# A decoder layer's output projection: the low parts of the weights made by an adding transfer within SBUF

## The chip, the cores and the metric

The kernel runs on one core of a Trainium2 chip. The metric is the device time of one execution in microseconds; the median of several executions is compared. The profile is of one execution more, and its own time is given beside its span.

## What is computed

One post-norm decoder layer for 256 tokens of width 2048: a wide input projection, dilated-window attention and a causal pooling mixer in parallel, gated and merged, then the output projection, the residual and a layer norm. The change touches the output projection alone:

```python
merged = g_attn * (y_attn @ w_proj_attn) + g_pool * (y_pool @ w_proj_pool)   # 256 x 2048
out = merged @ w_out                                                        # w_out: 2048 x 2048, float32
return layer_norm(DEEPNORM_ALPHA * x + out, ln_gamma, ln_beta)
```

## The kernel before

All weights come as 161 chunks of 128 x 2048 float32 (1 MiB), in the order in which TensorE uses them. Float32 products are made from two rounded parts: a weight `w` is split into `hi` (w rounded to the matmul's type, float32r) and `lo` = w - hi, an activation likewise, and three products hi x hi, hi x lo, lo x hi are summed in PSUM (`product`, L328 to L330).

A ring of `RING` = 3 slots holds each chunk three times: `w_raw` (as loaded), `w_hi` and `w_lo`. Chunk n uses slot n % 3. Four engines pass a chunk on:

- SyncE loads `w_raw` of chunk n + 3 as soon as the low part of chunk n is made (L302 in a loop, L307 for the last chunks: it waits on `lo_split`). It issues in chunk order, and after the last chunk the eight stores of the output.
- ScalarE copies `w_raw` to `w_hi` in two halves (`hi_part`, L576), as soon as the chunk has landed and TensorE has finished the chunk that had the slot before (`split_hi`, L578: it waits on `chunk_done` of chunk n - 3; `AHEAD` = 2 chunks ahead of TensorE).
- VectorE subtracts, `w_lo` = `w_raw` - `w_hi`, half by half (`lo_part`, L725), counting `lo_split` up by 2 for a chunk.
- TensorE waits on `lo_split` for the half that it needs next (L538, L547 in the output projection).

Chunks 0 to 96 are the first stage (eight heads and the pooling map), 97 to 144 the second (gates and the merge), and 145 (`C_FIRST`) to 160 the output projection. There a chunk holds four k-tiles of 512 output columns, four chunks make one block of 512 columns, and four blocks the 2048. For the first twelve chunks TensorE does both token tiles of a chunk, 24 matmuls of 128 x 512 (L531 to L541). The last four chunks are done for token tile 0 first (L543 to L549, 12 matmuls a chunk), then for token tile 1 in two halves of 256 columns (L551 to L558), so that the first tile's norm runs beside the second tile's matmuls. The last chunk's parts lie in tiles of their own (`last_hi`, `last_lo`), as its slot is still held.

On ScalarE, the split of chunk e of this stage (145 + e) stands in the loop at L680 and the one at L683 (e = 2 to 14), the last chunk at L688; the first two were split in the stage before. On VectorE, the subtractions stand at L993, and between them, at the end of each block, the residual is added from PSUM (`add_rows`), with the norm's statistics and the product with gamma. At the start of the stage ScalarE issues four loads for the tail (gamma, beta, the norm's rows; L675 to L678). GpSimd has no work in this kernel.

Of the kernel before, what the change touches and what calls it, by code (L numbers as in the profile page):

```python
# [24 lines left out]
ALU = mybir.AluOpType  # L25
ACT = mybir.ActivationFunctionType
# [21 lines left out]
OT = D_MODEL // P  # L48
# [3 lines left out]
RING = 3  # L52
AHEAD = 2
# [14 lines left out]
C_FIRST = B_FIRST + B_STEPS * B_CHUNKS  # L68
CHUNKS = C_FIRST + OT
# [34 lines left out]
def layer_kernel(nc, first_d, x_d, stream_d, bias_d, scale_d, gamma_d, rows_d, row_kind_d, ident_d, mask_d,  # L104
                 coef_d, inv_d, beta_d, out_d):
    with ExitStack() as ctx:
        def sem(name):
            return ctx.enter_context(nc.semaphore(name))
# [108 lines left out]
        x_lo_done = sem("x_lo_done")  # L217
        hi_split = sem("hi_split")
        lo_split = sem("lo_split")
        chunk_done = sem("chunk_done")  # L220
        act_evac = sem("act_evac")
        tanh_done = sem("tanh_done")
# [39 lines left out]
        block = ctx.enter_context(nc.Block())  # L262
# [4 lines left out]
        def piece_raw(q):  # L267

            return first_raw[:, PIECES[q][0] * PIECE_COLS:PIECES[q][1] * PIECE_COLS]
# [5 lines left out]
        def piece_w(q):  # L275
            before, upto = PIECES[q]
            return piece_raw(q)[:, (upto - before) * SEQ:(upto - before) * PIECE_COLS].rearrange(
                "p (n c) -> p n c", n=ABREAST)

        def landed(eng, n, j, i, per):  # L280

            eng.wait_ge(raw_landed[(n + j) % RING], 16 * ((n + j) // RING) + i * (16 * per // RING))


        @block.sync
        def _(sp):
            def load(slot, chunk):
                sp.dma_start(w_raw[:, slot, :], stream_d[chunk, :, :]).then_inc(raw_landed[slot], 16)

            for q, (before, upto) in enumerate(PIECES):  # L290
                lies = slice(P * before * PIECE_COLS, P * upto * PIECE_COLS)
                sp.dma_start(piece_raw(q), first_d[lies].rearrange("(p c) -> p c", p=P)).then_inc(piece_landed[q], 16)
            for slot in range(RING):
                load(slot, RING + slot)
            for dst, src in ((mask[:, :], mask_d), (ident[:, :], ident_d), (coef[:, :], coef_d),
                             (gate_bias[:, :], bias_d), (pool_scale[:, :], scale_d), (inv[:, :, :], inv_d)):
                sp.dma_start(dst, src).then_inc(consts_landed, 16)
            whole = (CHUNKS - RING) // RING
            with sp.Fori(1, whole) as i:
                for j in range(RING):  # L300

                    sp.wait_ge(lo_split, i * (2 * RING) + 2 * (j + 1))  # L302
                    sp.dma_start(w_raw[:, j, :],
                                 stream_d[bass.ds(i * RING + (RING + j), 1), :, :]
                                 .rearrange("a p n -> (a p) n")).then_inc(raw_landed[j], 16)
            for n in range(RING * (whole + 1), CHUNKS):
                sp.wait_ge(lo_split, 2 * (n - RING + 1))  # L307
                load(n % RING, n)

            for n in range(TT * BLOCKS):  # L310

                sp.wait_ge(out_ready, n + 1)
                t, cols = n // BLOCKS, slice(n % BLOCKS * BLOCK, (n % BLOCKS + 1) * BLOCK)
                sp.dma_start(out_d[t, :, cols], res[:, t, cols]).then_inc(out_landed, 16)
            sp.wait_ge(out_landed, 16 * TT * BLOCKS)
# [3 lines left out]
        def _(pe):  # L319
# [163 lines left out]
            slot = POOL_MAP % RING  # L483
# [34 lines left out]
            def out_products(n, kk, t):  # L518

                c, k = (n - C_FIRST) // BLOCK_CHUNKS, (n - C_FIRST) % BLOCK_CHUNKS * BLOCK_KT + kk  # L520
                cols, tokens = slice(kk * BLOCK, (kk + 1) * BLOCK), slice(t * P, (t + 1) * P)
                if k == 0 and c >= 2:

                    pe.wait_ge(rows_added, TT * (c - 2) + t + 1)
                return product(block_sum(c, t)[:, :], merged[:, k, 0, tokens], merged[:, k, 1, tokens],
                               out_weights(n, 0)[:, cols], out_weights(n, 1)[:, cols], k == 0, k == KT - 1)
# [4 lines left out]
            for n in range(C_FIRST, CHUNKS - BLOCK_CHUNKS):  # L531
                if n == C_FIRST + BLOCK_CHUNKS - 1:

                    pe.wait_ge(merged_split, OT)
                for kk in range(BLOCK_KT):
                    if kk % 2 == 0:

                        pe.wait_ge(lo_split, 2 * n + kk // 2 + 1)  # L538
                    for t in range(TT):
                        done = out_products(n, kk, t)  # L540
                done.then_inc(chunk_done, 1)  # L541

            for n in range(CHUNKS - BLOCK_CHUNKS, CHUNKS):  # L543
                for kk in range(BLOCK_KT):
                    if kk % 2 == 0:

                        pe.wait_ge(lo_split, 2 * n + kk // 2 + 1)  # L547
                    done = out_products(n, kk, 0)
            done.then_inc(first_rows_done, 1)  # L549

            for h in range(2):  # L551
                pe.wait_ge(rows_added, (TT + 2, TT * 3)[h])
                for k in range(KT):
                    n, kk = CHUNKS - BLOCK_CHUNKS + k // BLOCK_KT, k % BLOCK_KT
# [16 lines left out]
        def _(act):  # L571
            activation = nc.scalar.activation

            def hi_part(slot, half):
                cols = slice(half * HALF * P, (half + 1) * HALF * P)
                activation(w_hi[:, slot, cols], w_raw[:, slot, cols], ACT.Copy).then_inc(hi_split, 1)  # L576

            def split_hi(n, j, i, per):  # L578
                landed(act, n, j, i, per)
                if n or j >= RING or per:  # L580

                    act.wait_ge(chunk_done, FROM + n + j - AHEAD + i * per)
                for half in range(2):
                    hi_part((n + j) % RING, half)

            def correction(n, j, i, per, pair=False, apart=False):

                act.wait_ge(chunk_done, FROM + n + j + 1 + i * per)
                if pair:

                    act.wait_ge(proj_free, FROM + banked(n, j) - 2 + i * banked_per(n))
                    activation(corr_pair[:, :, :], proj_pair[:, :, SEQ:2 * SEQ], ACT.Copy).then_inc(act_evac, 1)
                else:
                    b = (n + j) % 2
                    source = attn_ps[:, SEQ:2 * SEQ] if apart else proj_ps[:, b, SEQ:2 * SEQ]
                    activation(corr[:, b, :], source, ACT.Copy).then_inc(act_evac, 1)  # L596

                act.wait_ge(proj_free, FROM + banked(n, j) + i * banked_per(n))
# [64 lines left out]
            with act.Fori(0, B_STEPS) as i:  # L663
                for j in range(B_CHUNKS):
                    split_hi(B_FIRST, j + AHEAD, i, B_CHUNKS)
                    correction(B_FIRST, j, i, B_CHUNKS, pair=j % 3 == 2)
                    if j % 3 < 2:
# [4 lines left out]
                                   scale=0.5).then_inc(tanh_done, 1)  # L672
# [6 lines left out]
            whole = (OT - AHEAD) // RING  # L679
            with act.Fori(0, whole) as i:  # L680
                for j in range(RING):
                    split_hi(C_FIRST, j + AHEAD, i, RING)
            for e in range(whole * RING + AHEAD, OT - 1):  # L683
                split_hi(C_FIRST, e, 0, 0)
            landed(act, CHUNKS - 1, 0, 0, 0)
            for half in range(2):
                cols = slice(half * HALF * P, (half + 1) * HALF * P)
# [6 lines left out]
                activation(rstd[:, t:t + 1], mv[:, t, 2:3], ACT.Sqrt).then_inc(std_ready, 1)  # L694
            act.wait_ge(row_turned, 1)
            activation(shift_rows[0:ROWS, 1, :], value_ps[0:ROWS, 0:P], ACT.Copy).then_inc(shift_rows_ready, 1)


        @block.vector
        def _(dve):  # L700
# [27 lines left out]
            def split_lo(n, j, i, per):  # L728
                slot = (n + j) % RING
                for half in range(2):  # L730

                    dve.wait_ge(hi_split, 2 * (n + j) + half + 1 + i * (2 * per))
                    lo_part(slot, half)
# [255 lines left out]

            chain.link(nc.vector.memset(shift_parts[:, :, :], 1.0))  # L990
            for e in range(OT - 1):
                if e + AHEAD < OT - 1:
                    split_lo(C_FIRST, e + AHEAD, 0, 0)  # L993
                if e + AHEAD == OT - 1:
                    for half in range(2):
                        cols = slice(half * HALF * P, (half + 1) * HALF * P)
                        dve.wait_ge(hi_split, 2 * (CHUNKS - 1) + half + 1)
                        tt(last_lo[:, cols], w_raw[:, (CHUNKS - 1) % RING, cols], last_hi[:, cols].bitcast(F32),
                           ALU.subtract).then_inc(lo_split, 1)
                if e % BLOCK_CHUNKS == BLOCK_CHUNKS - 1:  # L1000
                    c = e // BLOCK_CHUNKS

                    dve.wait_ge(chunk_done, FROM + C_FIRST + e + 1)

                    dve.wait_ge(tail_landed, 16 * 5)
                    for t in range(TT):
                        add_rows(c, t)
                    for t in range(TT):
                        statistics(c, t)
                    chain.ready()  # L1010
                    for t in range(TT):
                        times_gamma(c, t)
                    if c == 0:
                        split_rows()
# [128 lines left out]
```

## Time and profile before

| | us |
|---|---|
| median of 2 runs | 953.16 (953.0 to 953.33) |
| time of the profiled execution | 952.73 |
| its span, first to last instruction | 951.0 |
| TensorE busy | 940.2 |
| VectorE busy | 638.2 |
| ScalarE busy | 422.9 |
| GpSimd busy | 0.2 |

Times in the profile are microseconds from the span's start. PE is TensorE's matmuls, PEld its weight loads, DVE VectorE, ACT ScalarE, POOL GpSimd, SP SyncE; a q behind a name is that engine's instruction queue (there the issue of a transfer is shown). Busy time is a share of each engine's own span, and matmuls overlap each other, so the start of one to the start of the next (233 ns for 512 columns) tells more than the length of one. The output projection lies between 852.5 and 942.3 us; what follows is the norm of the second token tile and the stores.

### The profile page before, as it was taken

Reading aid. Unit: us, or ns where it says so; the run is one execution under the profiler, and the core shown is the slowest. Engines: PE = TensorE matmul, PEld = TensorE weight load, DVE = VectorE, ACT = ScalarE, POOL = GpSimd, SP = SyncE. Lnnn points to the kernel's source line nnn. Section 1 sums busy time; section 2 is a strip of 40 time slices with the busy share of each in tenths; the row PEclk is TensorE's granted clock in tenths of the full one; section 3 lists DMA queues with packets and bytes.
Section 4 is the critical chain, followed back from the end, with each engine's and each line's share of the span. In section 5 each row is a group of like instructions: output and inputs, shape, how many; then the busy total and the mean of one; then the engine's idle time right before and its main releaser. Section 6 shows DMA issues by size and latency. Waiting matters only on the chain.

```text
span 951.0 us, 15052 instructions
## 1 busy us (share of the span) xinstructions
PE 940.2 (99%) x5388; PEld 836.1 (88%) x5388; DVE 638.2 (67%) x1004; ACT 422.9 (44%) x594; POOL 0.2 (0%) x4
## 2 busy tenths in 40 slices
PE   8999999999999999999999999999999999999996
PEld 7898998998998998998998999888888888888886
DVE  6767567567567567567567568666666666566866
ACT  6454354354354354354354355544445444443340
POOL 0000000000000000000000000000000000000000
PEclk9999999999999999999999999999999999999999
DMA  9645544544544544545544546555455554557432
GB/s 366 243 175 177 182 173 177 181 172 176 183 170 176 188 164 176 191 162 179 193 157 178 198 155 237 211 184 207 176 180 196 182 192 176 190 200 274 177 133 89
DMA packets 26680, 178.30 MB, mean 187 GB/s; under 512 B 3359, under 2 KB 3615, under 8 KB 6047
## 3 DMA queue, kind: packets, MB, share of 16 engines
q1 hardware_dynamic: 26208, 173.79, 50.0%
q10 hardware_dynamic: 452, 4.24, 1.1%
q8 instruction: 14, 0.23, 0.1%
q14 instruction: 6, 0.05, 0.0%
HBM read 175.92 MB, written 2.10 MB: 187 GB/s over the span
## 4 chain that ended last, share of the span: by engine, by line
PE 97%; DVE 1%; DMA 1%; ACT 0%; SPq 0%; issue 0%; DVEq 0%
PE proj_ps L334 40%; PE proj_ps L335 20%; PE attn_ps L334 6%; PE attn_ps L328 4%; PE attn_ps L330 4%; PE attn_ps L329 4%; PE attn_ps L335 3%; PE value_ps L328 3%; PE value_ps L330 3%; PE value_ps L329 3%; PE mixed_ps L328 1%; PE mixed_ps L330 1%; PE mixed_ps L329 1%; PE mixed_ps L449 1%; DMA first_raw<-in_first 1%; PE attn_ps L410 1%
## 5 line engine op out<-in xcount | busy, mean ns | idle before, releaser
L334 PE MATMUL proj_ps<-xt,w_hi 128*128 128x512 f32 x1648 | 578.2, 396 | 1.8 <-DVE w_lo L750 1.6
L335 PE MATMUL proj_ps<-xt,w_lo 128*128 128x256 f32 x1648 | 459.2, 279 | 0.0
L725 DVE TENSOR_TENSOR w_lo<-w_raw,w_hi 128x1024 fp32r<-128x1024 f32 x314 | 369.2, 1220 | 72.0 <-ACT w_hi L576 70.7
L334 PEld LDWEIGHTS proj_ps<-xt,w_hi 128*128 128x128 f32 x1648 | 309.7, 188 | 75.5 <-issue 1.8
L576 ACT ACTIVATE w_hi<-w_raw 128x1024 fp32r<-128x1024 f32 x314 | 314.1, 1051 | 43.4 <-PE mixed_ps L330 26.4
L335 PEld LDWEIGHTS proj_ps<-xt,w_lo 128*128 128x128 f32 x1648 | 310.6, 188 | 0.1
L596 ACT ACTIVATE corr<-proj_ps 128x256 f32<-128x256 f32 x103 | 39.6, 384 | 290.8 <-PE proj_ps L335 290.8
L739 DVE TENSOR_TENSOR qk_f<-proj_ps,corr 128x256 f32<-128x256 f32 x47 | 19.9, 424 | 77.7 <-ACT corr L596 77.7
L334 PE MATMUL attn_ps<-ya,w_hi 128*128 128x512 f32 x128 | 45.3, 394 | 0.0
L334 PE MATMUL attn_ps<-yp,w_hi 128*128 128x512 f32 x128 | 45.1, 392 | 0.0
L329 PE MATMUL attn_ps<-w_lo,xt 128*128 128x384 f32 x128 | 42.9, 335 | 0.0
L330 PE MATMUL attn_ps<-w_hi,xt 128*128 128x384 f32 x128 | 42.9, 335 | 0.0
L330 PE MATMUL value_ps<-w_hi,xt 128*128 128x384 f32 x128 | 42.8, 335 | 0.0
L328 PE MATMUL attn_ps<-w_hi,xt 128*128 128x384 f32 x128 | 42.8, 335 | 0.0
L329 PE MATMUL value_ps<-w_lo,xt 128*128 128x384 f32 x128 | 42.8, 334 | 0.0
L328 PE MATMUL value_ps<-w_hi,xt 128*128 128x384 f32 x128 | 42.8, 334 | 0.0
L739 DVE TENSOR_TENSOR gate_f<-proj_ps,corr 128x256 f32<-128x256 f32 x48 | 20.3, 424 | 31.4 <-ACT corr L596 31.0
L611 ACT ACTIVATE s_sb<-s_sb,nmax 128x384 f32<-128x384 f32 (+1 forms) x16 | 12.3, 770 | 58.5 <-DVE nmax L780 58.5
L335 PE MATMUL attn_ps<-ya,w_lo 128*128 128x256 f32 x128 | 35.9, 280 | 0.0
L335 PE MATMUL attn_ps<-yp,w_lo 128*128 128x256 f32 x128 | 35.8, 280 | 0.0
L334 PEld LDWEIGHTS attn_ps<-ya,w_hi 128*128 128x128 f32 x128 | 24.0, 188 | 5.5
L334 PEld LDWEIGHTS attn_ps<-yp,w_hi 128*128 128x128 f32 x128 | 24.0, 188 | 5.3
(168 smaller groups left out, 929.2 us busy)
## 6 DMA issues: line engine op xcount, KB each, us to landing
w_raw<-in_weights SPq DMA_DIRECT2D x158, 1024.0 KB, 4.8
first_raw<-in_first SPq DMA_DIRECT2D x6, 640.0 KB, 9.3
res<-in_x_rows ACTq DMA_DIRECT2D x1, 2048.0 KB
out_rows<-res SPq DMA_DIRECT2D x8, 256.0 KB, 2.1
first_raw<-in_first SPq DMA_DIRECT2D x4, 320.0 KB, 4.0
gamma<-in_gamma_row ACTq DMA_DIRECT2D x1, 1024.0 KB
beta<-in_beta_row ACTq DMA_DIRECT2D x1, 1024.0 KB
mask<-in_mask SPq DMA_DIRECT2D x1, 576.0 KB, 16.8
```

The source lines that it names most:

```text
L328: mm(out, a_hi, b_hi, start=first, stop=False)
L329: mm(out, a_hi, b_lo, start=False, stop=False)
L330: return mm(out, a_lo, b_hi, start=False, stop=last)
L334: mm(bank, w_hi[:, slot, cols], tile.rearrange("p a s -> p (a s)"), start=first, stop=False)
L335: return mm(bank[:, SEQ:2 * SEQ], w_lo[:, slot, cols], tile[:, 0, :], start=False, stop=last)
L410: done = turn(attn_ps[:, at + P + kt * P:at + 2 * P + kt * P], s_sb[:, src:src + P], ident[:, :])
L449: mm(out[:, :, queries], v_hi[:, kt, v], pt[:, g, :, cols], start=(g == 0 and kt == 0), stop=False)
L576: activation(w_hi[:, slot, cols], w_raw[:, slot, cols], ACT.Copy).then_inc(hi_split, 1)
L596: activation(corr[:, b, :], source, ACT.Copy).then_inc(act_evac, 1)
L611: activation(s_sb[:, cols], s_sb[:, cols], ACT.Exp, bias=nmax[:, t:t + 1], scale=SCALE, accum_out=den[:, t:t + 1]).then_inc(exp_done, 1)
L725: tt(w_lo[:, slot, cols], w_raw[:, slot, cols], w_hi[:, slot, cols].bitcast(F32), ALU.subtract).then_inc(lo_split, 1)
L739: tt(dst, source, corr[:, (n + j) % 2, :], ALU.add).then_inc(proj_free, 1)
```

## The change

For 13 of the 16 chunks of the output projection (147 to 159, from `SUMMED` = `C_FIRST` + `AHEAD` up to the last but one), VectorE no longer subtracts. ScalarE, after the two halves of `w_hi`, writes -1 times the raw chunk to `w_lo` in the same rounded type, which is the negative of `w_hi`. GpSimd then issues a transfer from `w_raw` to `w_lo` (1 MiB, within SBUF) that adds to what lies there, so `w_lo` = `w_raw` - `w_hi`. It waits for that transfer's landing (`lo_summed`) before it waits for the next negative. TensorE and SyncE wait for `lo_summed` of those chunks in place of `lo_split`; a whole chunk at a time. Chunks 145, 146 and 160 are split as before.

```diff
+        negative_done = sem("negative_done")
+        lo_summed = sem("lo_summed")
...
+        SUMMED = C_FIRST + AHEAD
+
+        def parts_ready(eng, n, half):
+
+            if SUMMED <= n < CHUNKS - 1:
+                eng.wait_ge(lo_summed, 16 * (n - SUMMED + 1))
+            else:
+                eng.wait_ge(lo_split, 2 * min(n, SUMMED) + half + 1)
...
-            whole = (CHUNKS - RING) // RING
+            whole = (SUMMED - 1) // RING
             with sp.Fori(1, whole) as i:
...
             for n in range(RING * (whole + 1), CHUNKS):
-                sp.wait_ge(lo_split, 2 * (n - RING + 1))
+                parts_ready(sp, n - RING, 1)
                 load(n % RING, n)
...
-                        pe.wait_ge(lo_split, 2 * n + kk // 2 + 1)
+                        parts_ready(pe, n, kk // 2)
...
+            def negative_part(slot):
+
+                activation(w_lo[:, slot, :], w_raw[:, slot, :], ACT.Copy, scale=-1.0).then_inc(negative_done, 1)
...
                     split_hi(C_FIRST, j + AHEAD, i, RING)
+                    negative_part((C_FIRST + j + AHEAD) % RING)
             for e in range(whole * RING + AHEAD, OT - 1):
                 split_hi(C_FIRST, e, 0, 0)
+                negative_part((C_FIRST + e) % RING)
...
+        @block.gpsimd
+        def _(pool):
+            for e in range(OT - 1 - AHEAD):
+                slot = (C_FIRST + e + AHEAD) % RING
+
+                pool.wait_ge(negative_done, e + 1)
+                pool.dma_start(w_lo[:, slot, :], w_raw[:, slot, :], accum_op=ALU.add).then_inc(lo_summed, 16)
+                pool.wait_ge(lo_summed, 16 * (e + 1))
...
             for e in range(OT - 1):
-                if e + AHEAD < OT - 1:
-                    split_lo(C_FIRST, e + AHEAD, 0, 0)
                 if e + AHEAD == OT - 1:
```

## Rows read from the trace of the kernel before

**Rows 1.** The page: span, busy time of each engine, and the chain's shares by engine.
```profile
span 951.0 us, 15052 instructions
...
PE 940.2 (99%) x5388; PEld 836.1 (88%) x5388; DVE 638.2 (67%) x1004; ACT 422.9 (44%) x594; POOL 0.2 (0%) x4
...
PE 97%; DVE 1%; DMA 1%; ACT 0%; SPq 0%; issue 0%; DVEq 0%
```

**Rows 2.** Windows of the output projection: each engine's busy us, clock, DMA share.
```profile
core 0: us, PE busy (x) PEld busy (x) DVE busy (x) ACT busy (x) POOL busy (x), PEclk, DMA share, GB/s
...
852.50:858.14 5.64, 5.64 (x27) 4.56 (x26) 4.36 (x8) 2.60 (x3) 0.00 (x0) 1.00 0.86 327
858.14:863.75 5.61, 5.61 (x26) 4.51 (x25) 2.92 (x3) 2.01 (x2) 0.00 (x0) 1.00 0.94 356
863.75:897.40 33.65, 33.65 (x146) 27.10 (x145) 22.41 (x21) 12.06 (x12) 0.00 (x0) 1.00 0.55 204
897.40:919.80 22.40, 22.40 (x98) 18.03 (x97) 13.13 (x14) 8.04 (x8) 0.00 (x0) 1.00 0.49 182
919.80:931.00 11.20, 11.20 (x50) 9.02 (x49) 8.32 (x10) 5.39 (x6) 0.00 (x0) 1.00 0.00 0
```

**Rows 3.** Timeline of TensorE: first matmuls of chunks 145 and 159 (start, length).
```profile
852.54 0.39 PE L328 MATMUL value_ps<-w_hi,merged 128*128 128x512 f32 x1
...
925.34 0.40 PE L328 MATMUL attn_ps<-w_hi,merged 128*128 128x512 f32 x1
```

**Rows 4.** Timeline of ScalarE: high parts of chunks 147, 148, 149 and 159.
```profile
855.07 2.01 ACT L576 ACTIVATE w_hi<-w_raw 128x1024 fp32r<-128x1024 f32 x2 [1.73 <-DVE pair_f L912]
858.34 2.01 ACT L576 ACTIVATE w_hi<-w_raw 128x1024 fp32r<-128x1024 f32 x2 [1.26 <-PE mixed_ps L330]
863.94 2.01 ACT L576 ACTIVATE w_hi<-w_raw 128x1024 fp32r<-128x1024 f32 x2 [3.59 <-PE mixed_ps L330]
...
920.00 2.01 ACT L576 ACTIVATE w_hi<-w_raw 128x1024 fp32r<-128x1024 f32 x2 [3.65 <-PE mixed_ps L330]
```

**Rows 5.** Groups by form from 855 us, and VectorE's timeline: the subtractions.
```profile
L725 DVE TENSOR_TENSOR w_lo<-w_raw,w_hi 128x1024 fp32r<-128x1024 f32 x26 | 30.5, 1217 | 16.8 <-ACT w_hi L576 16.8
...
865.03 2.36 DVE L725 TENSOR_TENSOR w_lo<-w_raw,w_hi 128x1024 fp32r<-128x1024 f32 x2 [3.24 <-ACT w_hi L576]
...
923.66 2.35 DVE L725 TENSOR_TENSOR w_lo<-w_raw,w_hi 128x1024 fp32r<-128x1024 f32 x2
```

**Rows 6.** Groups of ScalarE by form: its copies from SBUF at three widths.
```profile
L576 ACT ACTIVATE w_hi<-w_raw 128x1024 fp32r<-128x1024 f32 x314 | 314.1, 1051 | 43.4 <-PE mixed_ps L330 26.4 <-PE attn_ps L330 14.4 <-DVE pair_f L912 1.7
...
L603 ACT ACTIVATE w_hi<-first_raw 128x768 fp32r<-128x768 f32 x6 | 5.0, 830 | 0.0
...
L603 ACT ACTIVATE w_hi<-first_raw 128x384 fp32r<-128x384 f32 x4 | 2.0, 510 | 0.0
```

**Rows 7.** DMA: the weight queue's MB and share, the loads' time to landing.
```profile
q1 hardware_dynamic: 26208, 173.79, 50.0%
...
w_raw<-in_weights SPq DMA_DIRECT2D x158, 1024.0 KB, 4.8
```

**Rows 8.** The raw tile's instructions from 840 us: SyncE's issues, time to landing.
```profile
L288 SPq DMA_DIRECT2D w_raw<-in_weights x2: 338/338/338, 906.6 to 912.2; - x2
...
DMA to landing us min/median/max: 4.7/4.8/7.3
```

**Rows 9.** Windows of the start and the end: TensorE's clock (PEclk), engines' load.
```profile
10.00:12.00 2.00, 0.83 (x5) 0.53 (x4) 1.96 (x3) 1.78 (x3) 0.00 (x0) 1.00 1.02 422
12.00:20.00 8.00, 7.93 (x46) 6.75 (x45) 7.46 (x13) 5.66 (x9) 0.00 (x0) 1.00 1.02 424
...
946.50:947.50 1.00, 0.21 (x1) 0.00 (x0) 1.00 (x2) 0.00 (x0) 0.00 (x0) 1.00 0.17 68
947.50:949.00 1.50, 0.00 (x0) 0.00 (x0) 0.93 (x2) 0.00 (x0) 0.00 (x0) 0.55 0.97 378
949.00:951.00 2.00, 0.00 (x0) 0.00 (x0) 0.00 (x0) 0.00 (x0) 0.00 (x0) 0.50 0.53 207
```

More of the change, by code:

```diff
@@ L545, in _ @@
                     if kk % 2 == 0:
-                        pe.wait_ge(lo_split, 2 * n + kk // 2 + 1)
+                        parts_ready(pe, n, kk // 2)
                     done = out_products(n, kk, 0)
```

## The prediction

> **What bounds the kernel now.** I read the page first, for the engine that is never idle: TensorE is busy for 940.2 of 951.0 us, and the chain that ended last is 97% TensorE [rows 1]. So a microsecond saved elsewhere is worth nothing, and a microsecond for which TensorE waits is lost. The change lies in the output projection (chunks 145 to 160, the last 16), so I cut that stage out with windows, chunk by chunk. From 852.50 to 931.00 TensorE is busy for the whole of each window at granted clock 1.00 [rows 2]: it waits for no weight part. Its first matmul of chunk 145 starts at 852.54 and that of chunk 159 at 925.34 [rows 3]. ScalarE starts a chunk's high part each time TensorE leaves the slot; from 863.94 (chunk 149) to 920.00 (chunk 159) that is ten steps of 5.61 us, one chunk of TensorE's work [rows 4]. The last four chunks are first done for one token tile, so each takes half, 2.80 us: 919.75, 922.55, 925.35. VectorE's two subtractions are done 2.4 us after they start, well ahead [rows 5]; lead over TensorE is more than 2 us for most chunks and smallest at chunk 159, whose subtractions start at 923.66. The DMA engines are about half busy, 0.49 to 0.55 [rows 2].
>
> **The change, part by part.** *Removed:* 26 subtractions of 1217 ns, 31.6 us of VectorE [rows 5]. They lie wholly beside TensorE's work [rows 2], so their removal gives 0. VectorE's row additions at the ends of the blocks already start when TensorE ends them, and the tail of the kernel keeps its instructions: 0 again.
>
> *Added on ScalarE:* 13 copies of 128x2048. The trace has the same copy at 384, 768 and 1024 columns: 510, 830 and 1051 ns [rows 6]. The slope is (830-510)/384 = 0.83 ns per column, so 2048 columns cost 1051 + 1024 x 0.83 = 1.90 us. With the two high halves (2.01 us) ScalarE works 3.9 us of each 5.61, where it now idles 3.59 [rows 4]. It still keeps pace: 0. What it does move is the start of what follows. Chunk 147's high part starts at 855.07 and ends at 857.08, so its negative is there at 859.0, and chunk 159's, starting at 920.00, at 923.9.
>
> *Added on GpSimd and the DMA engines:* 13 transfers of 1 MiB from one tile of SBUF into another, each adding. GpSimd does nothing else (four instructions, 0.2 us in all [rows 1]), so nothing is queued behind it but the next transfer. But it waits for each transfer's landing before it goes on. The 13 are therefore a serial chain, and the question is one number: A, the time from one landing to the next. TensorE waits for the whole transfer before it starts a chunk, where one half was enough.
>
> *The sum.* The first transfer can start at 859.0, the last ends at 859.0 + 13A, and TensorE wants the result at 925.34 [rows 3]. From there on 951.0 - 925.3 = 25.7 us remain as now, and the profiled run's time lies 1.7 us over its span (952.7 against 951.0; its time is 0.4 us under the median of the runs shown, 953.2). So the time is 859.0 + 13A + 25.7 + 1.7 = 886.4 + 13A, and the chain breaks even at A = 66.3/13 = 5.1 us. Under that a second path holds: the last transfer can't start before chunk 159's negative at 923.9, so the time is never under 923.9 + A + 27.4.
>
> *What A is.* No row shows an adding transfer, or one within SBUF, so it is bounded by the weight loads. Queue 1 moved 173.79 MB in 50.0% of 951.0 us [rows 7], which is 2.87 us of the 16 engines for 1 MiB. A load of 1 MiB lands in 4.8 us [rows 7], so 1.93 us of that is fixed. From below: if the addition costs no more than a copy, and nothing competes, A = 4.8. An addition has to read both the destination and the source, so my estimate doubles the engine time: 1.93 + 2 x 2.87 = 7.67. Next, the other traffic: SyncE's load of chunk n+3 now waits for the transfer of chunk n, because that reads the raw slot. That same landing lets GpSimd issue the next transfer. So a load and a transfer start together each time, and a load takes up to 2.87 us of the engines from the transfer: 7.67 + 2.87 = 10.54 if all of that delays it, 7.67 if the load runs in the transfer's fixed part. That loads do slow each other is seen where ScalarE's loads for the tail share the engines (0.86 to 0.94 busy [rows 2]): the slowest weight load takes 7.3 us there [rows 8]. From above: read, read and write as three passes, and the load, 1.93 + 4 x 2.87 = 13.4. Between two neighbours that both have a reason, 7.67 and 10.54, I take the middle: A = 9.1, time 886.4 + 118.3 = 1004.7 us, 52 us over the profiled run. Put another way, a period of 5.61 us would have to hold 2.87 us of load and 5.74 us of addition, 8.6 us of engine time: even without a fixed part this doesn't fit.
>
> The Trainium skill, "Collectives: The Full Stack" (section on the bandwidth ceiling), says that an add in the transfer path costs no cycles of its own, but needs two source reads through one queue and so runs at half the rate of a copy; no row of this trace shows such a transfer, and by it the doubled figure is the right one.
>
> *What waits behind.* Behind SyncE's wait stand the later loads and, at the end, the stores. The raw slot's cycle is load, 3.9 us of ScalarE, transfer, over three chunks: even with the 7.3 us load (7.3 + 3.9 + 9.1)/3 = 6.8, under A, so the serial chain covers it. It decides only if GpSimd stopped waiting for each landing. Chunk 160 is still split by VectorE and is ready before chunk 159's transfer lands: its load is released two transfers earlier.
>
> **The rivals.**
> (a) *The transfer is as quick as a load: not slower.* Place: the same chain; it decides below A = 5.1 and stays within 2% (19 us) up to A = 6.57. At A = 4.8 the second path holds: 923.9 + 4.8 + 27.4 = 956.1 us. For it: no traffic to HBM, one 8 KB row per partition, a half idle set of engines [rows 2]. Against it: the second read, and a load that starts at the same moment.
> By the Trainium skill, "DMA: Bandwidth & Descriptors" (anatomy of a transfer issued from GpSimd), one transfer takes about 2.0 us plus its bytes at 436 GB/s, an estimate of 4.4 us for 1 MiB, and by that the time would be this rival's, about 956 us; the fit there is for loads, and no run here shows it for an addition.
> (b) *The addition is slower than two reads.* Same place, A of 12 or more: at 13.4 the time is 886.4 + 174.3 = 1060.7 us. For it: nothing in the trace bounds what the engines do with an addition, or what GpSimd takes to make its descriptors (SyncE's own issue is quick, 0.34 us [rows 8]). Against it: reads and writes of the loads run side by side, at up to 424 GB/s with the engines full [rows 9].
> (c) *TensorE's clock falls in the gaps.* At A = 9.1 TensorE idles 3.5 us before each chunk. In the start, with TensorE busy for 0.83 of 2 us, the clock stayed at 1.00, the 2.4 GHz level; at the end, after its last matmuls of 946, it stands at 0.55 and then 0.50, the 1.2 GHz level [rows 9]. At the lower level a chunk takes up to 11.2 us. As long as that is near A the transfers still set the pace, and a TensorE without gaps has its clock back; what is surely paid is the end, chunks 159 and 160 at 2.80 us each, doubled: +5.6, so 1010 us.
> (d) *The freed VectorE brings something.* It would have to be in the tail, which waits for TensorE up to 942.3; nothing in the stage waits for VectorE now. 0 us, so a gain over 2% has no place to come from.
>
> **How the numbers follow.** A difference of about 2% is what a measurement of this kernel can tell from no change. A between 6.6 and 12 (972 to 1042 us): 0.46 with the clock held, 0.12 with (c) on top. Rival (a): 0.19. Rival (b): 0.22. Faster: 0.01, for what I don't see. The predicted time is that of the forecast with the clock held, 1005 us. The range leaves out half of (a), where A is under 5.7, and nearly half of (b): 960 to 1060 us, the last being three passes and a load. Faster by over 2% 0.01, within 2% 0.19, slower 0.80.
>
> **What the profile after would show.** Right: TensorE idle before each of chunks 147 to 159, released by the DMA or GpSimd; the period between those chunks steady, near 9 us and over 5.61; GpSimd's issues one landing apart; VectorE down by 31 us and ScalarE up by 25 us with no effect. Clock: the granted clock of the stage's windows. Loads: their median time to landing over 4.8 us in that stage. Wrong: transfers landing within 5.1 us (then TensorE has no gap but the last), or a time that does not follow 886.4 + 13A with the A that the trace shows, which would mean that something other than the serial chain sets the pace.

## The result and the profile after

The changed kernel takes 1031.9 us (median; 1031.1 to 1032.7) against 953.2 us: 1.083 times as long, 95% interval 1.081 to 1.085. Slower, as forecast, and inside the range, but 27 us above the predicted 1005 us.

The page of the kernel after, with the lines that answer to [rows 1] and [rows 7]; the line of the clock gives it in tenths for 40 slices of the span:

```profile
span 1030.8 us, 15020 instructions
...
PE 969.4 (94%) x5388; PEld 854.5 (83%) x5388; DVE 607.9 (59%) x978; ACT 446.3 (43%) x607; POOL 11.5 (1%) x17
...
PEclk9999999999999999999999999999999999877878
...
PE 83%; issue 7%; DMA 7%; ACT 1%; DVE 1%; POOL 0%; ACTq 0%; SPq 0%; DVEq 0%; POOLq 0%
...
w_raw<-in_weights SPq DMA_DIRECT2D x158, 1024.0 KB, 4.8
w_lo<-w_raw POOLq DMA_DIRECT2D x13, 1024.0 KB, 11.1
```

VectorE has lost 30.3 us and ScalarE gained 23.4, about what the instructions moved take. Neither counts. What counts is the last line: a transfer takes 11.1 us from issue to landing, twice one chunk of TensorE's work. TensorE's waits in the stage, and GpSimd's, from the waits (total, times, longest):

```profile
POOL w_lo L722 <- DMA w_lo<-w_raw: 115.4, 11, 11.3
...
PE attn_ps L339 <- DMA w_lo<-w_raw: 27.2, 7, 6.9
...
PE value_ps L339 <- DMA w_lo<-w_raw: 24.3, 6, 4.8
```

TensorE waits 13 times, once for each transfer, 51.5 us in all (27.2 and 24.3); GpSimd does nothing but wait for the landing before. GpSimd's timeline shows the serial chain: the first issue, two in the middle, and the last; behind them the transfer's time to landing for the last one alone, and TensorE's first matmul of chunk 159:

```profile
859.02 1.00 POOL L722 DMA_DIRECT2D w_lo<-w_raw  x1 [858.56 <-ACT w_lo L599]
...
891.04 0.86 POOL L722 DMA_DIRECT2D w_lo<-w_raw  x1 [10.29 <-DMA w_lo<-w_raw]
902.38 0.86 POOL L722 DMA_DIRECT2D w_lo<-w_raw  x1 [10.48 <-DMA w_lo<-w_raw]
...
995.03 0.86 POOL L722 DMA_DIRECT2D w_lo<-w_raw  x1 [10.61 <-DMA w_lo<-w_raw]
```
```profile
DMA to landing us min/median/max: 6.9/6.9/6.9
```
```profile
1002.00 0.80 PE L339 MATMUL attn_ps<-w_hi,merged 128*128 128x512 f32 x1 [2.77 <-DMA w_lo<-w_raw]
```

The chain begins at 859.02 (859.0 was worked out) and TensorE has its last result at 1002.00: 143.0 us for 13 transfers, A = 11.0 us. That is a mean: the first period is 9.8 us, the eleven after it 11.5 on average. The last transfer is the only one with no load beside it, and it lands in 6.9 us; the others take some 4 us more.

Windows of the same execution: eleven periods of the chain, the last transfer, the six us behind it, and the rest of the matmuls (columns as in [rows 2]):

```profile
868.85:995.03 126.18, 82.17 (x253) 61.80 (x254) 18.43 (x23) 41.51 (x34) 9.45 (x11) 0.78 0.79 183
995.03:1002.00 6.97, 4.20 (x13) 3.01 (x13) 0.00 (x0) 0.00 (x0) 0.86 (x1) 0.74 0.74 150
1002.00:1008.00 6.00, 6.00 (x14) 4.80 (x15) 0.00 (x0) 0.00 (x0) 0.00 (x0) 0.50 0.00 0
1008.00:1022.00 14.00, 14.00 (x107) 13.40 (x106) 9.56 (x18) 0.20 (x1) 0.00 (x0) 1.00 0.20 76
```

The clock's mean in the stage is 0.78: it falls in or just behind the gaps and comes back before the next chunk is done. This explains why TensorE waits for 51.5 us only, though the chain ends 76.7 us later than TensorE wanted it (143.0 against 66.3): the other 25 us are its own chunks running longer, 7.2 to 8.7 us for a whole chunk in place of 5.61. They cost nothing more, as TensorE would have waited in that time. For the first 6 us after the last landing it is still at 0.50, 1.2 GHz. From 1002.00 the kernel needs 28.8 us to its end, where it needed 25.7 us from 925.34 on before [rows 3]: 3.1 us more. So the sum is 859.0 + 143.0 + 28.8 + 1.9 (outside the span) = 1032.7 us, the profiled execution's own time.

### The profile page after: what moved, and what is told of

The parts are those of the page before. It is cut to its first block, busy times and chain, and to the rows that moved or that the text cites. A ratio compares the mean times of both kernels' runs of the same rounds, so it can differ in the third digit from the quotient of the medians.

```text
span 1030.8 us, 15020 instructions
## 1 busy us (share of the span) xinstructions
PE 969.4 (94%) x5388; PEld 854.5 (83%) x5388; DVE 607.9 (59%) x978; ACT 446.3 (43%) x607; POOL 11.5 (1%) x17
## 4 chain that ended last, share of the span: by engine, by line
PE 83%; issue 7%; DMA 7%; ACT 1%; DVE 1%; POOL 0%; ACTq 0%; SPq 0%; DVEq 0%; POOLq 0%
PE proj_ps L345 37%; PE proj_ps L346 18%; DMA w_lo<-w_raw 6%; PE attn_ps L345 6%; PE attn_ps L339 3%; PE attn_ps L340 3%; PE attn_ps L341 3%; PE attn_ps L346 3%; PE value_ps L341 2%; PE value_ps L339 2%; PE value_ps L340 2%; PE mixed_ps L460 1%; DMA first_raw<-in_first 1%; PE attn_ps L421 1%; PE mixed_ps L462 0%
## 5 line engine op out<-in xcount | busy, mean ns | idle before, releaser
L752 DVE TENSOR_TENSOR w_lo<-w_raw,w_hi 128x1024 fp32r<-128x1024 f32 x288 | 338.7, 1220 | 55.2 <-ACT w_hi L587 53.9
L339 PE MATMUL attn_ps<-w_hi,merged 128*128 128x512 f32 (+1 forms) x56 | 27.1, 484 | 27.2 <-DMA w_lo<-w_raw 27.2
L339 PEld LDWEIGHTS attn_ps<-w_hi,merged 128*128 128x128 f32 x56 | 13.5, 241 | 33.0 <-DMA w_lo<-w_raw 30.4
L339 PE MATMUL value_ps<-w_hi,merged 128*128 128x512 f32 x32 | 16.2, 507 | 24.3 <-DMA w_lo<-w_raw 24.3
## 6 DMA issues: line engine op xcount, KB each, us to landing
w_lo<-w_raw POOLq DMA_DIRECT2D x13, 1024.0 KB, 11.1
```

Of the source, the lines that this page charges most:

```text
L339: mm(out, a_hi, b_hi, start=first, stop=False)
L752: tt(w_lo[:, slot, cols], w_raw[:, slot, cols], w_hi[:, slot, cols].bitcast(F32), ALU.subtract).then_inc(lo_split, 1)
```

## The experiments

The theory from the prediction: GpSimd's transfers are a chain, one after the other's landing, and a transfer's period is a fixed part, the engines' time for an addition that reads twice, and that for the load released at the same moment. The rivals: ScalarE's copies and the new order of waits cost the time; the addition is slow by itself; the engines are simply full. Lines are those of the changed kernel.

### VectorE adds in place of the transfer

```diff
-                pool.dma_start(w_lo[:, slot, :], w_raw[:, slot, :], accum_op=ALU.add).then_inc(lo_summed, 16)
...
+                    dve.wait_ge(negative_done, e + 1)
+                    for half in range(2):
+                        cols = slice(half * HALF * P, (half + 1) * HALF * P)
+                        tt(w_lo[:, slot, cols], w_raw[:, slot, cols], w_lo[:, slot, cols].bitcast(F32),
+                           ALU.add).then_inc(lo_split, 1)
```


> ScalarE still writes the negatives of the 13 chunks, but VectorE adds the raw chunk to them, in halves and in place; no transfer within SBUF. Theory (the transfers alone cost the time): TensorE waits for nothing in the stage, 953 us within 3. Rival (ScalarE's 13 longer copies, or the order in which chunks are handed on, cost it): clearly over 970 us.

953.3 us against 952.9 beside it, ratio 1.0004 (0.9995 to 1.0014). The stage's window, columns as above:

```profile
852.50:931.00 78.50, 78.50 (x338) 62.92 (x338) 51.05 (x56) 53.21 (x44) 0.00 (x0) 1.00 0.51 188
```

ScalarE has all its new work (53.2 us of 78.5) and TensorE waits for nothing. So the 79 us come with the transfers and the waits for their landings. It also shows that 0 was the right price for ScalarE's copies.

### The loads beside the transfers cut to 64 KB

```diff
-                load(n % RING, n)
+                if n < SUMMED + RING:
+                    load(n % RING, n)
+                else:
+                    sp.dma_start(w_raw[:, n % RING, 0:P], stream_d[n, :, 0:P]).then_inc(raw_landed[n % RING], 16)
```


> The changed kernel, but the loads of chunks 150 to 160 bring only 128 of 2048 columns (64 KB), so these chunks are multiplied with stale weights. Theory (a transfer takes about 7 us by itself, and the load that is released at the same moment adds the rest): period of the transfers 6.9 to 7.3 us as for the last one after the change, time 886.4 + 13 x 7.1 = 979 us, a little more if the clock falls. Rival (the adding transfer, or GpSimd's making of it, is slow by itself): period stays near 11.3 us, time near 1030 us.

988.3 us, ratio 1.038 (1.036 to 1.039). GpSimd's timeline and the chain's queues over eleven periods (queue and kind: packets, MB, share of the 16 engines):

```profile
875.72 0.86 POOL L725 DMA_DIRECT2D w_lo<-w_raw  x1 [6.37 <-DMA w_lo<-w_raw]
882.93 0.86 POOL L725 DMA_DIRECT2D w_lo<-w_raw  x1 [6.35 <-DMA w_lo<-w_raw]
890.16 0.86 POOL L725 DMA_DIRECT2D w_lo<-w_raw  x1 [6.36 <-DMA w_lo<-w_raw]
...
905.86 0.86 POOL L725 DMA_DIRECT2D w_lo<-w_raw  x1 [7.63 <-DMA w_lo<-w_raw]
```
```profile
q0 software_dynamic: 1584, 11.54, 68.9%
q1 hardware_dynamic: 1584, 0.72, 3.1%
```

The period is 7.2 us, as expected, so 44 of the 79 us go with the load. The time is 9 us above the expected 979: the first transfer, beside the tail's loads, takes 9.5 us, and three of the others take 7.7 to 9.0 us (the last line above ends one of 8.5); why these three do is open. Even so, a transfer by itself is longer than TensorE's 5.61 us for a chunk, and 7.2 x 13 breaks the chain's limit of 66.3 us.

### A copy in place of the addition

```diff
-                pool.dma_start(w_lo[:, slot, :], w_raw[:, slot, :], accum_op=ALU.add).then_inc(lo_summed, 16)
+                pool.dma_start(w_lo[:, slot, :], w_raw[:, slot, :]).then_inc(lo_summed, 16)
```


> The changed kernel, but the 13 transfers copy the raw chunk over the low part without adding, so those low parts are wrong. Theory (the addition reads twice): engine time of a transfer falls from 5.1 to about 2.9 us and the period from 11.3 to about 7.7 us, the loads still in it: time 886.4 + 13 x 7.7 = 987 us. Rival (the cost is that of any transfer issued from GpSimd within SBUF): no change, near 1032 us.

998.2 us, ratio 1.047 (1.046 to 1.049). GpSimd's timeline, the last copy's time to landing (no load beside it), and the queues from 875.67 to 957.16, nine periods:

```profile
893.73 0.53 POOL L722 DMA_DIRECT2D w_lo<-w_raw  x1 [8.37 <-DMA w_lo<-w_raw]
902.58 0.53 POOL L722 DMA_DIRECT2D w_lo<-w_raw  x1 [8.32 <-DMA w_lo<-w_raw]
```
```profile
DMA to landing us min/median/max: 4.3/4.3/4.3
```
```profile
q1 hardware_dynamic: 1296, 9.44, 44.9%
q0 software_dynamic: 1296, 9.44, 29.0%
```

Alone, the copy lands in 4.3 us where the addition takes 6.9. The engines' time of one copy is 0.290 x 81.49 / 9 = 2.6 us. For the addition, the same working over eleven periods of the changed kernel, whose queues stood at

```profile
q0 software_dynamic: 1584, 11.54, 44.1%
q1 hardware_dynamic: 1584, 11.54, 34.9%
```

gives 0.441 x 126.18 / 11 = 5.1 us. So the addition takes 1.9 times the copy. That fits a second read; no run separates the read from the adding itself. But the period was 9.05 us (81.49/9), not the 7.7 expected; the load beside it again costs more than its own 2.87 us. Its packets take 0.449 x 81.49 / 9 = 4.1 us here and 0.349 x 126.18 / 11 = 4.0 us in the changed kernel.

### No wait for the landing

```diff
-                pool.dma_start(w_lo[:, slot, :], w_raw[:, slot, :], accum_op=ALU.add).then_inc(lo_summed, 16)
-                pool.wait_ge(lo_summed, 16 * (e + 1))
+                pool.dma_start(w_lo[:, slot, :], w_raw[:, slot, :], accum_op=ALU.add).then_inc(lo_summed[slot], 16)
...
```


> The changed kernel, but GpSimd does not wait for a transfer's landing before it issues the next; each slot of the ring has its own count. Theory (serial chain with about 2.3 us per transfer in which the engines move nothing): that part overlaps, and what stays is the engines' own 5.1 + 4.0 = 9.1 us for a transfer and a load: 859 + 2 + 13 x 9.1 + 27.4 = 1007 us. Rival (the engines are full, the wait costs nothing): 1028 to 1034 us. Rival (the raw slot's cycle of load, ScalarE and transfer sets the pace once the wait is gone): near (6.4 + 3.9 + 11)/3 = 7.1 us a chunk, 979 us.

997.8 us, ratio 1.047 (1.045 to 1.049), 34 us under the changed kernel and 9 under the 1007 that the theory gave. A window of nine periods, its queues, and the median us from issue to landing:

```profile
884.00:960.00 76.00, 56.48 (x210) 43.28 (x208) 13.59 (x17) 34.46 (x29) 7.74 (x9) 0.89 0.95 247
```
```profile
q0 software_dynamic: 1296, 9.44, 62.9%
q1 hardware_dynamic: 1279, 9.30, 31.5%
...
w_lo<-w_raw POOLq DMA_DIRECT2D x9, 1024.0 KB, 10.3
w_raw<-in_weights SPq DMA_DIRECT2D x8, 1024.0 KB, 10.4
```

Now the engines are 0.95 busy, against 0.79 in the changed kernel, and the period is 76/9 = 8.4 us: 0.629 x 76 / 9 = 5.3 us for an addition and 0.315 x 76 / 8.9 = 2.7 us for a load (9.30 MB are 8.9 loads). The theory had put 9.1, with 4.0 for the load. So in a chain some 2.4 us of each period move nothing; without the chain the engines are nearly full, and the period lies above 5.61 us all the same. The raw slot's cycle now closes as well: load, ScalarE and transfer are 10.4 + 3.9 + 10.3 = 24.6 us for three chunks, 8.2 us each. Full engines would make the landings that long, but this run can't tell the two limits apart. With the landings that the expectation put in, the cycle would have been 7.1 us and the time 979 us, and that is not what came.

### Both: no wait, and small loads

> Both edits at once: GpSimd waits for no landing, and the loads of chunks 150 to 160 bring 128 of 2048 columns, so these chunks are multiplied with stale weights. Theory (what is lost is engine time for transfer and load, and the part of each transfer in which nothing moves): 13 transfers of 5.1 us of the engines fit into TensorE's 5.61 us a chunk, and a landing of 6.9 us fits into the 7.05 us that lie between a chunk's negative and TensorE's use of it; so 953 to 962 us, with TensorE waiting only for the first ones, beside the tail's loads. Rival (an adding transfer keeps others of its kind from running beside it): no gain over small loads alone, 988 us.

970.6 us, ratio 1.019 (1.017 to 1.020): the bottleneck is nearly gone, yet the time missed the expected 953 to 962. TensorE's waits and the clock (window of the chain):

```profile
PE attn_ps L342 <- DMA w_lo<-w_raw: 5.9, 4, 3.1
PE value_ps L342 <- DMA w_lo<-w_raw: 5.1, 3, 4.4
```
```profile
858.00:941.00 83.00, 72.02 (x287) 55.05 (x285) 18.43 (x23) 48.92 (x40) 11.48 (x13) 0.94 0.88 185
```

4.4 of the 11.0 us are the first transfer's, beside the tail's loads. The rest are waits of 0.3 to 3.1 us in later chunks, which the expectation did not have: the median landing is 7.7 us, over the 7.05 us that are there. From chunk 145 to chunk 159 TensorE takes 89.4 us (851.57 to 940.99) in place of 72.8 before: besides the waits 5.6 us, most of them behind the two longest, where the clock fell (the three chunks from 867.37 took 19.2 us in place of 16.8 at a mean clock of 0.88, chunk 158 4.5 in place of 2.8 at 0.63).

### Every other chunk

Chunks 148, 150, ... 158 go back to VectorE's subtraction; GpSimd's loop runs over `range(0, OT - 1 - AHEAD, 2)`.

> Only chunks 147, 149, ... 159 (seven) go by ScalarE's negative and the transfer, the six between them by VectorE's subtraction as before. Two chunks of TensorE's work, 11.2 us, stand against one transfer and two loads (5.1 + 2 x 2.9 = 10.9 us of the engines). Theory (a transfer has to land within the 7.05 us between its negative and TensorE's use): with a load beside it it lands after about 9 us, so each of seven costs some 2 us: 967 us, within 960 to 975. Rival (only the period counts, and 11.2 us are enough): 953 to 956 us. Rival (each transfer costs what it cost after the change, 79/13 = 6.1 us): 995 us.

974.9 us, ratio 1.023 (1.021 to 1.024). Seven transfers, seven waits:

```profile
PE value_ps L340 <- DMA w_lo<-w_raw: 8.4, 3, 4.8
PE attn_ps L340 <- DMA w_lo<-w_raw: 6.7, 4, 4.0
```
```profile
DMA to landing us min/median/max: 7.0/9.7/13.3
```

The engines had room (0.79 busy in that stretch) and the period was long enough, but a landing after 9.7 us doesn't fit between a negative and its use. The rival by which only the period counts falls: landing time is a second condition. The waits are 15.1 us, 2.2 for each transfer, near the 2 us estimated. The 3.1 us a transfer that the time shows have more in them: the two chunks behind the wait of 4.8 us took 13.2 us in place of 11.2 at a mean clock of 0.85, those behind the wait of 3.3 us 13.0 at 0.87, and the tail, whose first 6 us ran at 0.53, took 28.5 us in place of 25.7. Behind the waits of 0.4 to 1.6 us the clock stayed at 1.00. So here, where the chain of transfers does not set the pace, the clock's fall does cost time, and the estimate had left it out.

### Half by transfer, half by VectorE

```diff
-                activation(w_lo[:, slot, :], w_raw[:, slot, :], ACT.Copy, scale=-1.0).then_inc(negative_done, 1)
+                activation(w_lo[:, slot, HALF * P:], w_raw[:, slot, HALF * P:], ACT.Copy, scale=-1.0).then_inc(negative_done, 1)
...
-                pool.dma_start(w_lo[:, slot, :], w_raw[:, slot, :], accum_op=ALU.add).then_inc(lo_summed, 16)
+                pool.dma_start(w_lo[:, slot, HALF * P:], w_raw[:, slot, HALF * P:], accum_op=ALU.add).then_inc(lo_summed, 16)
```


> Each of the 13 chunks is shared: VectorE subtracts the first 1024 columns, ScalarE's negative and the transfer (512 KB) make the second 1024. Theory (a transfer is a fixed part, its bytes at the engines' rate, and the load beside it): 1.8 + 2.55 + 2.9 to 4.3 = 7.3 to 8.7 us a transfer, so 979 to 997 us. Rival (a transfer's cost is per transfer, its issue and landing): period stays near 11 us, time near 1030 us. Rival (only the load beside it counts): the same period as for a copy, 8.9 us, 1000 us.

997.1 us, ratio 1.046 (1.045 to 1.048). The queues from 874.53 to 946.95, eight periods, and the last transfer's landing:

```profile
q1 hardware_dynamic: 1152, 8.39, 44.0%
q0 software_dynamic: 1152, 4.19, 29.3%
```
```profile
DMA to landing us min/median/max: 4.5/4.5/4.5
```

The period is 72.42/8 = 9.05 us: 2.7 for the half addition, 4.0 for the load, and 2.4 that are left. That is the period of the copy of a whole chunk, which takes about the same of the engines, 2.6 us. So the engines' part goes with the bytes, half of 5.1 us for half the chunk, and only the 2.4 us come with each transfer whatever its size; the rival of a cost per transfer, with a period near 11 us, falls. This run alone can't tell the theory (up to 8.7 us) from the third expectation (8.9 us). The four serial runs together do: what is left after the packets of both queues is 126.18/11 - 5.1 - 4.0 = 2.4 us in the changed kernel, 9.05 - 2.6 - 4.1 = 2.4 with the copy, 2.4 here, and 7.5 - 5.2 - 0.2 = 2.1 with small loads.

### The clock kept up by extra matmuls

```diff
+            def filler(times):
+                for _ in range(times):
+                    mm(attn_ps[:, 0:512], merged[:, 0, 0, 0:P], merged[:, 0, :, :].rearrange("p a s -> p (a s)"),
+                       start=True, stop=True)
...
                 done.then_inc(chunk_done, 1)
+                if n >= C_FIRST + BLOCK_CHUNKS - 1:
+                    filler(20)
...
                     done = out_products(n, kk, 0)
+                if n < CHUNKS - 2:
+                    filler(32)
```


> The changed kernel with extra matmuls into an unused PSUM bank behind each chunk from 148 on (20 of 128x512 a chunk, 32 behind chunks 157 and 158), so that TensorE works on while it waits; they end before the transfer lands. Theory (the clock falls in the gaps, which costs only behind the last transfer, where the tail took 28.8 us in place of 25.7): granted clock 1.00 in the stage, 1029 us, 3 us under the changed kernel. Rival (the tail is longer for another reason): clock 1.00, time 1031 to 1033 us. Rival (the gaps were needed): over 1034 us.

1033.4 us, ratio 1.084 (1.083 to 1.086). The clock was 1.00 from 980 to 1003 us, but the extra matmuls ran until 1004.26, past the last landing (994.30 + 8.4). With fewer of them (22 for 32):

> As with the clock kept, but 22 extra matmuls in place of 32 behind chunks 157 and 158: there the 32 ended at 1004.26 us, after the last transfer had landed, and held TensorE up. Theory (the fall of the clock costs what the tail shows, 28.8 us after the change against 26.1 us with the clock kept): clock 1.00 at chunk 159, and 1029 to 1030 us if the last transfer lands 6.9 us after its issue as in the changed kernel. Rival (the extra matmuls cost elsewhere what they save, or the last transfer lands later again, 8.4 us): 1031 us or more.

1032.3 us, ratio 1.083 (1.082 to 1.085): too few behind chunk 157, where a gap of 2.9 us was left; the clock fell to 0.50 behind it, in chunk 158, and the extra matmuls that followed ran until 1004.33, past the last landing (995.06 + 7.1). With 32 behind chunk 157 and 18 behind chunk 158:

> As before it, with 32 extra matmuls behind chunk 157 (with 22 the clock fell there) and 18 behind chunk 158, 4.2 us, so that they end before the last transfer's landing, 7.1 us after its issue. Theory (with the clock at 1.00 the tail takes 26.0 us, as it did in both runs with extra matmuls, and TensorE starts chunk 159 at the landing): 1.7 + 26.0 + the landing at about 1002.2 = 1029.9 us, 2 us under the changed kernel. Rival (the fall of the clock costs nothing that can be had back): 1031.5 us or more.

1032.3 us, ratio 1.083 (1.081 to 1.084). Windows, and TensorE's first matmul of chunk 159:

```profile
994.00:1003.00 9.00, 7.89 (x35) 5.97 (x33) 0.58 (x1) 0.64 (x2) 0.86 (x1) 1.00 0.65 130
1003.00:1021.00 18.00, 16.45 (x113) 15.15 (x113) 9.56 (x18) 0.20 (x1) 0.00 (x0) 1.00 0.15 59
```
```profile
1004.76 0.50 PE L339 MATMUL attn_ps<-w_hi,merged 128*128 128x512 f32 x1 [1.55 <-DMA w_lo<-w_raw]
```

With the clock kept, the tail from 1004.76 to the span's end at 1030.6 takes 25.8 us, as before the change; after the change it took 28.8. So the 3 us of the tail are the clock's. They were not had back in the total of any of the three runs: here the last transfer was issued 1.2 us later than in the changed kernel, and landed 8.4 us after its issue where the changed kernel's landed after 6.9. Why is open. An instruction fetch lay near that transfer, but one lay near the last transfer of the run with 22 as well, which landed after 7.1 us.

## Why the prediction was right, and where it was off

**What bounds the kernel, and the removed and added work beside it: right.** VectorE's 30 us and ScalarE's 23 us moved without effect; VectorE's additions in place of the transfer gave 953.3 us. The copy of 2048 columns, worked out at 1.90 us, took 1.89.

**The sum's form: right.** 886.4 + 13A with the measured A of 11.0 gives 1029.4; the 3 us that are missing are rival (c), the clock. The serial chain sets the pace, as forecast.

**A: mis-sized, 9.1 for 11.0.** This is the step that failed, and in it the term for the load beside the transfer. The sum was 1.93 for the fixed part, 5.74 for the addition and half of 2.87 for the load; the eleven middle periods measure 2.4, 5.1 and 4.0, 11.5 in all. So the fixed part was a little short and the addition a little long, together 7.67 against the 7.2 measured with the load taken away. The load was given 0 to 2.87 and half of that chosen, because it might run in the transfer's fixed part. Little of it could: it is issued 0.3 us before the transfer and moves its first bytes about 0.8 us later (890.77 and 891.6 in one period), while the last transfer, alone, moves its first 1.4 us after its issue (995.03 and 996.4). That leaves less than 1 us ahead of the transfer. Once both move, the load's packets take 4.0 us in all, over the upper end; why they take longer than 2.87 is not shown. "The load costs all of its engine time" would have given 10.54 and 1023 us. The middle of the two values was a choice and not a working, and the direction did not hang on it: 7.67 gives 986 us, slower too.

The Trainium skill, "Collectives: The Full Stack" (the bandwidth ceiling), has an add in the transfer path at half a copy's rate for its second read; the copy's 2.6 us against the addition's 5.1 agree with that ratio.

**The raw slot's cycle: right for the changed kernel,** where the chain is longer. Without the wait for the landing it is about as long as the period that the engines' load gives, and that run can't tell the two apart. Chunk 160 was ready in time: TensorE's 13 waits for weights in the stage are all for transfers.

**Rival (a): fell.** An addition alone lands in 6.9 us; only a copy comes near a load (4.3 against 4.8). The Trainium skill, "DMA: Bandwidth & Descriptors" (anatomy of a transfer issued from GpSimd), puts 1 MiB at an estimate of 4.4 us; that agrees with the copy here and not with the addition, for which the measurement decides.

**Rival (b): fell.** The engines' 5.1 us for an addition lie near two passes (5.74) and far from three (8.6). That the period comes near the 12 us of this rival is the load's doing.

**Rival (c): happened, at a smaller price.** It had 0.12. The clock fell at the gaps, 3.1 us were paid at the end, where 5.6 were worked out as though two chunks ran wholly at the lower level. In the stage itself it cost nothing, as the rival had it: the chunks stayed shorter than the period, and with extra matmuls in the gaps (clock 0.95 and more) the time was the same. It did cost time where the chain no longer set the pace: with every other chunk, some 4 us in the stage and 2.8 in the tail.

**Wider than the sum: landing time.** That a landing has to fit the 7 us between ScalarE's negative and TensorE's use stood only in the second path for the last chunk; at every chunk it costs TensorE a wait even when the period is long enough (974.9 us with every other chunk).

## What to carry to other kernels

Work that moves from a compute engine to the DMA engines is to be priced in the time of those engines, beside what they already carry in that stretch: here 2.9 us of loads in each 5.61 us left 2.7 for an addition that needs 5.1. Then look at the order: an issuer that waits for each landing adds the transfer's fixed part to every period (here 2.4 us), and a load that is released by the same landing meets the next transfer and should be counted in full (here its 2.87 us became 4.0). And when the engine relieved was not the bound (VectorE hidden under TensorE), there is nothing to win that would pay for it.

## What was not expected of the hardware

A load of 1 MiB whose packets take 2.87 us of the engines takes 4.0 to 4.1 us beside a transfer within SBUF that has just started with it, whether that is a copy or an addition; with several transfers in flight and the engines 0.95 busy it is 2.7 us again. Why is not shown. GpSimd's issue of a transfer takes 0.86 us for an addition and 0.53 for a copy, where SyncE's takes 0.33. And TensorE's clock, which stayed up through the 2 us with 0.83 of work at the start [rows 9], fell at the gaps of this stage (mean 0.78), in one run behind a gap of 2.9 us.
